# Two-layer encoder on eight cores: the low halves of the late weights move from GpSimd to VectorE

## What was changed

VectorE makes the low half of every piece after the first of the output projection (73 pieces; before, every second one, 37 of them). GpSimd's loop over them is gone. The piece that GpSimd made after the attention's normalising is made by VectorE right behind the one that it already made there; VectorE's other calls were there before and did nothing for GpSimd's pieces.

```diff
         def by_vector(n):
-            return n in (0, N_Q1 + 3, N_Q1 + 5, N_V1) or n > N_LATE and (n - N_LATE) % 2 == 1
+            return n in (0, N_Q1 + 3, N_Q1 + 5, N_V1) or n > N_LATE
...
         @block.gpsimd
...
-            for n in range(N_LATE + 1, len(PIECES)):
-                split_piece(n)
-
         @block.vector
...
                 if n == HEADS1 - 1:
                     split_piece(N_LATE + 1)
+                    split_piece(N_LATE + 2)
                 if 3 <= n < HEADS1 + 3:
                     split_probs1(n - 3)
```

## The computation

```python
D_MODEL, FFN_HIDDEN = 1024, 2816

def swiglu(h, w1, w3, w2):
    return (jax.nn.silu(h @ w1) * (h @ w3)) @ w2

for l in range(2):
    hn = rms_norm(h, mix_norm_g[l])
    h = h + (mla_conv_mixer, gqa_axial_mixer)[l](hn, ...)      # ends in "o @ w_out"
    h = h + swiglu(rms_norm(h, ffn_norm_g[l]), ffn_w1[l], ffn_w3[l], ffn_w2[l])
return h[:, N_META:]
```

## Baseline

| | before |
|---|---|
| time, median of 2 runs | 909.46 us (908.71 to 910.2) |
| profiled execution: its own time, its span | 910.29 us, 908.5 us |
| TensorE busy (share of the span) | 855.9 us (94%) |
| VectorE busy | 431.7 us (48%) |
| ScalarE busy | 354.9 us (39%) |
| GpSimd busy | 429.4 us (47%) |
| GpSimd L1395, all low halves | 121 + 12 + 12 pieces, 2.49 us in the mean for the first group |
| DMA, late weights: issue to landing | 5.6 us |

### Its profile

One profiled execution on the slowest core, in us unless ns is written; L12 is line 12 of the kernel. 1 busy time (PEld: TensorE's weight loads), 2 busy tenths in 40 slices (PEclk: granted clock), 3 DMA queues, 4 the chain that ended last, 5 costly groups with the idle time before them and its releaser, 6 DMA issues.

```text
span 908.5 us, 14711 instructions; the slowest of 8 cores (903.4 to 908.5 us)
## 1 busy us (share of the span) xinstructions
PE 855.9 (94%) x6258; PEld 809.3 (89%) x6258; DVE 431.7 (48%) x619; ACT 354.9 (39%) x542; POOL 429.4 (47%) x208
## 2 busy tenths in 40 slices
PE   7999999889899999999999999999999776889997
PEld 6999999789899999999999999999999675666665
DVE  4433563767444422222322221012316887589997
ACT  5542333446442322222232222223225335666664
POOL 2532434434253344444444444443443544479996
PEclk7998999899999999999999999999999689999999
DMA  8421222200033133332332332223234407579990
GB/s 248 130 80 48 70 71 78 86 1 2 1 94 93 56 108 92 82 88 89 94 94 93 94 87 82 88 88 96 96 94 127 146 25 231 183 227 321 311 317 29
DMA packets 29116, 100.81 MB, mean 111 GB/s; under 512 B 3474, under 2 KB 3602, under 8 KB 29052
## 3 DMA queue, kind: packets, MB, share of 16 engines
q1 hardware_dynamic: 28512, 98.92, 35.6%
q10 hardware_dynamic: 540, 0.96, 0.3%
HBM read 99.34 MB, written 0.52 MB: 110 GB/s over the span
## 4 chain that ended last, share of the span: by engine, by line
PE 74%; DVE 18%; ACT 3%; issue 2%; DMA 1%; SPq 0%; DVEq 0%; ACTq 0%
PE PS L407 24%; PE PS L409 23%; PE PS L408 23%; DVE lo_ring L1507 9%; DVE stat L1484 1%; DMA hT<-in_hT 1%; ACT hi_ring L1032 1%; PE PS L554 1%; PE PS L543 1%; DVE stat L1485 1%; PE PS L692 1%; DVE stat L1893 1%; DVE stat L1483 1%; DVE stat L1698 1%; ACT probs L1305 1%
## 5 line engine op out<-in xcount | busy, mean ns | idle before, releaser
L1395 POOL TENSOR_TENSOR lo_ring<-raw_ring,hi_ring 128x1024 fp32r<-128x1024 f32 (+1 forms) x121 | 301.2, 2493 | 381.1 <-ACT hi_ring L1032 381.1
L1032 ACT ACTIVATE hi_ring<-raw_ring 128x1024 fp32r<-128x1024 f32 (+1 forms) x138 | 143.5, 1043 | 382.0 <-PE PS L409 378.1
L407 PE MATMUL PS<-x_hi,lo_ring 128*128 128x264 f32 x992 | 288.5, 291 | 4.5 <-DVE x_lo L1495 2.2
L409 PE MATMUL PS<-x_hi,hi_ring 128*128 128x264 f32 x992 | 285.0, 287 | 0.0
L408 PE MATMUL PS<-x_lo,hi_ring 128*128 128x264 f32 x992 | 284.8, 287 | 0.0
L407 PEld LDWEIGHTS PS<-x_hi,lo_ring 128*128 128x128 f32 x992 | 189.9, 191 | 7.0 <-DVE x_lo L1495 4.6
L408 PEld LDWEIGHTS PS<-x_lo,hi_ring 128*128 128x128 f32 x992 | 190.8, 192 | 0.1
L409 PEld LDWEIGHTS PS<-x_hi,hi_ring 128*128 128x128 f32 x992 | 190.5, 192 | 0.0
L408 PE MATMUL PS<-u_lo,hi_ring 128*128 128x264 f32 x352 | 100.2, 285 | 0.0
L409 PE MATMUL PS<-u_hi,hi_ring 128*128 128x264 f32 x352 | 99.9, 284 | 0.0
L407 PE MATMUL PS<-u_hi,lo_ring 128*128 128x264 f32 x352 | 99.8, 283 | 0.0
(11 more groups left out here) (275 smaller groups left out, 1569.5 us busy)
## 6 DMA issues: line engine op xcount, KB each, us to landing
raw_ring<-in_weights SPq DMA_DIRECT2D x126, 512.0 KB, 3.6
late_hi<-in_weights SPq DMA_DIRECT2D x24, 512.0 KB, 5.6
late_lo<-in_weights SPq DMA_DIRECT2D x24, 512.0 KB, 5.8
raw_ring<-in_weights SPq DMA_DIRECT2D x12, 384.0 KB, 3.1
hT<-in_hT SPq DMA_DIRECT2D x8, 264.0 KB, 8.1
key_table<-in_key_rope ACTq DMA_DIRECT2D x1, 530.0 KB
y<-y_out SPq DMA_DIRECT2D x2, 256.0 KB, 2.0
line<-in_line_rope SPq DMA_DIRECT2D x1, 264.0 KB, 10.5
```

What stands on the lines that cost most here:

```text
L407: T.matmul(out, a_lo, b_hi, start=first, stop=False)
L409: return T.matmul(out, a_hi, b_hi, start=False, stop=last)
L1032: A.activation(parts_of(n)[0], raw_of(n), ACT.Copy).then_inc(w_rounded, 1)
L1395: G.tensor_tensor(parts_of(n)[1], raw_of(n), parts_of(n)[0].bitcast(F32), ALU.subtract).then_inc(w_split, 1)
```

## On the chip

The edit saved 1.4% of the run time.

| | before | after |
|---|---|---|
| time, median | 909.36 us (907.76 to 910.39, 6 runs) | 896.43 us (894.89 to 898.53, 7 runs) |
| ratio to before, 95% interval | | 0.9862 (0.9845 to 0.9879) |
| profiled execution: its own time, its span | 910.29 us, 908.5 us | 894.89 us, 893.0 us |
| VectorE busy | 431.7 us, 619 instructions | 418.2 us, 655 instructions |
| GpSimd busy | 429.4 us | 315.8 us |

The change saves 12.9 us, or 1.4%. VectorE does 36 more subtractions and is busy 13.5 us less.

A forecast was written before the change was run, and what follows sets the result against it. It took the last feed-forward block to be bound by VectorE, its subtractions stretched by GpSimd. Blocks save 11 us, square-root steps 3, the attention gives back 1.2: 13 us of 909.5, so 896.5 us, range 889 to 904.

The forecast's parts named there:

- VectorE's subtractions were slow because of GpSimd: Feed-forward blocks: subtractions of about 3.1 us fall to 1.23 us without GpSimd, a block to 8.2 us on VectorE.
- TensorE sets the pace then: Feed-forward blocks after the change: six pieces take TensorE 8.4 us, about 8.9 us with the turn of the hidden block.
- the number of blocks, 9.5: Feed-forward: about 9.5 blocks save 1.15 us each, 11 us.
- The square-root steps: After the first projection: two stretches of about 2 us are lost, of which 3 us are counted as saved.
- The transfers: Weight loads must rise from 314 to 353 GB/s, perhaps not entirely; twelve slots of lead soften it, end near 894 us.
- The subtraction given back in the attention: Attention's chain: one more subtraction on VectorE gives back 1.2 us of the gain.

## Looking back

### Why the prediction was right, and where its terms were off

The prediction was 896.5 us for a change that measured 896.43 us. Its main mechanism held; two terms were mis-sized and balanced each other, and two effects had no place in the sum. That the two times agree to 0.1 us is luck. Point by point:

- **VectorE's subtractions were slow because of GpSimd.** The prediction read 3.1 us in the blocks and 1.23 us where GpSimd was idle, and expected 1.23 us everywhere. The changed kernel shows 1.21 to 1.23 us. This is the main cause of the gain, and it is shown both ways: GpSimd made to subtract idle buffers again, which nobody waits for, brought single subtractions back to 3.07 us, the block from 8.63 to 13.42 us and the kernel to 956.8 us; GpSimd's subtraction cut to 32 columns in the kernel before, with VectorE's work untouched, brought them to 1.225 us and the kernel from 909.3 to 891.6 us. The prediction also ruled out the transfers, because they ran at 352 to 377 GB/s during the short subtraction; that was misread, since the subtraction that it named (794.35 to 795.58 us) ran while 153 GB/s were moved. The conclusion holds: on another core of the same execution a subtraction took 1.23 us at 366 GB/s with GpSimd idle, and all of them do in the changed kernel at 317 to 344. The two engines took turns: a VectorE instruction that met one of GpSimd's ended as if it had begun when that one was over. The Trainium skill, "SBUF — State Buffer", section "SBUF: two separate sides", calls the ports that the two share "an **exclusive lock**, not a bandwidth split", held for the whole instruction, for a VectorE instruction with two SBUF inputs against a GpSimd instruction that reads SBUF. By that rule, the trace agrees: a one-column step of 0.16 us took 2.28 us and ended 0.02 us after GpSimd's; the gated drain, with one operand in PSUM, kept its 0.47 us.
- **TensorE sets the pace then.** Expected 8.9 us a block; measured 8.63: 36 matmuls at 0.2337 us are 8.41 us and the two transposes of the hidden block 0.22. The prediction had allowed half a microsecond for these, so it gave each block 1.15 us to save where the steady ones saved 1.44. It was balanced by the number of blocks, 9.5. Take as a mark the VectorE instruction that forms the gated hidden block, once in each block (the gate): 8 full blocks lie between the second gate and the tenth, which took 80.57 us before (811.12 to 891.69) and 68.81 after (806.98 to 875.79), 11.8 us less, where the prediction had 11. Two gates lie 10.07 us apart before (821.19 and 831.26) and 8.63 after (841.28 and 849.91).
- **The square-root steps.** The prediction read two stalls of about 2 us in the small steps of VectorE behind the output projection, and counted 3 us of them. Both are gone: each of these steps takes 0.16 us or less in the changed kernel. From the first product of the feed-forward to the second gate it took 18.51 us before and 15.75 after, 2.8 us less: 1.6 up to the first gate, 1.2 behind it. The subtractions of the first blocks lie in the same stretch, and no run tells the two apart.
- **The transfers.** The worry was that 353 GB/s might not be had, and that the twelve slots of lead would soften it. Both came true. A block of 8.63 us wants 365 GB/s; the changed kernel got 311 to 344 at a full share, and a load took 13.3 to 13.9 us to land late in the stage in place of 5.6. Halving their bytes left the kernel at 898.3 us, no faster, at the same ratio to before (0.9859 beside 0.9862). But the lead was almost used up: the last loads were rounded within about 1 us of landing, where 9 us or so lay between before, and in another profiled execution of the change the slowest core waited for loads in its last blocks and needed 104.0 us from the feed-forward to the end, about 2 us more than the median core. The sum had no term for that. The Trainium skill, "HBM Reference", section "Specifications (TRN2)", gives about 358 GB/s for each core when both of a pair stream; the best 20 us of the changed kernel's slowest core, with all eight cores loading, ran at 347.
- **The subtraction given back in the attention.** Expected 1.2 us. From VectorE's first subtraction of late weights to the first product of the output projection it took 12.4 us before, and 13.5 us on five cores of the profiled execution and 14.7 or 14.8 us on three after the change: 1.1 or 2.3 us more. What VectorE adds is one subtraction, 1.1 us. The rest goes with the clock: behind that wait TensorE's matmuls come 0.43 us apart, its lower level, in place of 0.234, for about 6 us on one of those three cores and for about 3.5 us on one of the five. Why it stays longer on some cores is open, and the prediction had no term for it. With the output projection's pieces left shared with GpSimd it was 12.4 us again, and the kernel took 895.5 us beside 896.9 on the same chip.

In sum, the stretch from the first product of the feed-forward to the end fell by 14.0 us in the medians of the cores (116.0 to 102.0), and the slowest cores show its parts: 11.8 in the full blocks and 2.8 ahead of them, less 0.4 lost behind them. The 1.1 to 2.3 us given back in the attention leave 11.7 to 12.9, and the measured times differ by 12.9.

One limit of the result lay outside the prediction. On one chip the variant with the change in the blocks alone took 905.9 us: four of its cores had a granted clock of 0.81 in the blocks and needed 111.5 to 113.3 us from the feed-forward to the end where cores at 1.00 needed 102. Their block took 9.72 us in place of 8.63, close to the 10.07 of the kernel before. Against the kernel before, which took 910.0 us there, 4.1 us of the gain were left; on a chip without such cores the same variant took 895.5 us against 910.0. The whole change was not measured on the first chip.

### What to carry to other kernels

When two engines share out the same elementwise work and each looks full, look for one instruction of the one that ran while the other was idle. If it is much shorter there, they take turns, the sharing adds their times, and the slower engine should get none of it, or VectorE's instruction should have an operand in PSUM, like the gated drain, which lost nothing. Check what comes next on the path, here TensorE at 8.6 us a block (VectorE alone would need about 7.6: six steps of 1.13 us and 0.81), since only the difference to that is gained, and since a kernel that has become TensorE's also takes on TensorE's clock. Check the transfers in the same way: if the faster stage uses up data faster than they arrive, the slots of lead hide it only as long as they last.

### What the runs showed of the hardware

- Not only long instructions suffer: one column on VectorE (0.16 us) waited 2.28 us for a GpSimd subtraction of 2.41 us. Two such meetings in one chain of small dependent steps cost it 4.3 us.
- With all eight cores loading, and 311 to 344 GB/s arriving on a core that used up 365, the time from issue to landing of a 512 KB transfer grew from 4.6 to 14.1 us within 80 us, while the DMA share stood at 1.00 and TensorE stayed full. When it had grown to 15.8 us on one core of another execution, ScalarE waited for it.
- Cores of one chip had granted clocks of 1.00 and 0.81 in the same stretch of the same execution. With TensorE full, that was 102 against 111.5 to 113.3 us. Paced by VectorE and GpSimd it did not show: with GpSimd busy again, a block took 13.4 us at 0.81 and at 1.00, and the median of the kernel before moved by 0.6 us between the chips.
